# One signal for each of an expert's three weight matrices, waited for in every tile

**Profile.** The page is one execution under the profiler, slowest core; times in us unless marked ns, Lnnn a source line. Parts: engine busy times, 40 slices in busy tenths (PEclk is TensorE's granted clock), DMA queues, the critical chain, the costliest instruction groups (busy, mean ns, idle before and its releaser), DMA issues.

```text
span 1160.7 us, 19226 instructions
## 1 busy us (share of the span) xinstructions
PE 1024.2 (88%) x7030; PEld 617.7 (53%) x7031; DVE 569.4 (49%) x1332; ACT 346.8 (30%) x489; POOL 244.3 (21%) x277
## 2 busy tenths in 40 slices
PE   6899999967999976999995699999999999599980
PEld 1444444423677674455554366666666675366650
DVE  5655877875999984544556122222222222122224
ACT  3715666546544431123222011111111111011113
POOL 3000002131113111001101323232333333223230
PEclk9999999988999988999997799999999999799995
DMA  9821257530231324622225676987646479979938
GB/s 362 304 78 64 91 186 205 145 81 5 65 84 44 71 73 141 245 108 81 84 91 181 227 244 213 332 277 239 213 117 210 106 213 303 342 231 341 309 88 298
DMA packets 104627, 205.84 MB, mean 177 GB/s; under 512 B 9912, under 2 KB 39240, under 8 KB 104208
## 3 DMA queue, kind: packets, MB, share of 16 engines
q1 hardware_dynamic: 87280, 175.66, 43.8%
q0 software_dynamic: 14736, 28.66, 11.1%
q10 hardware_dynamic: 2576, 1.07, 0.5%
HBM read 171.49 MB, written 27.05 MB: 171 GB/s over the span
## 4 chain that ended last, share of the span: by engine, by line
PE 69%; DMA 13%; DVE 12%; ACT 3%; issue 2%; SPq 1%; POOL 0%; POOLq 0%; DVEq 0%; ACTq 0%
DMA arena<-w 10%; PE bank L1627 10%; PE bank L1654 10%; PE bank L1636 9%; PE bank L1401 6%; PE bank L1570 6%; PE bank L1393 6%; PE bank L1373 3%; PE bank L1431 3%; PE bank L1461 3%; PE bank L1525 2%; PE bank L1338 2%; DMA arena<-w_mod 2%; PE bank L1446 1%; PE bank L1448 1%
## 5 line engine op out<-in xcount | busy, mean ns | idle before, releaser
L823 ACT ACT_TABLE_LOAD x40 | 51.3, 1283 | 423.4 <-PE bank L1627 423.4
L1627 PE MATMUL bank<-arena 128*64 128x256 f32 x1280 | 148.5, 386 | 20.8 <-DMA arena<-w 19.5
L1296 DVE TENSOR_TENSOR arena<-arena,bank 128x128 f32<-128x128 f32 x80 | 23.0, 288 | 261.4 <-ACT arena L823 208.6
L1636 PE MATMUL bank<-arena 128*64 128x128 f32 x2560 | 146.6, 273 | 0.0
L1654 PE MATMUL bank<-arena 128*64 128x512 f32 x640 | 146.2, 598 | 0.0
L1636 PEld LDWEIGHTS bank<-arena 128*64 128x64 f32 x2560 | 142.5, 137 | 5.7
L1627 PEld LDWEIGHTS bank<-arena 128*64 128x64 f32 x1280 | 93.3, 139 | 86.9 <-issue 45.9
L1570 PE MATMUL bank<-arena 128*128 128x512 f32 x256 | 113.3, 596 | 1.5 <-DVE arena L1151 1.5
L575 POOL DMA_INDIRECT arena<-normed_tokens,arena x42 | 42.9, 1022 | 292.5 <-DVE arena L1273 259.7
L1654 PEld LDWEIGHTS bank<-arena 128*64 128x64 f32 x640 | 42.4, 136 | 75.2 <-issue 75.2
L1461 PE MATMUL bank<-arena 128*128 128x512 f32 x128 | 63.4, 644 | 17.1 <-ACT arena L677 10.1
(11 more groups left out here) (293 smaller groups left out, 1429.8 us busy)
## 6 DMA issues: line engine op xcount, KB each, us to landing
arena<-w SPq DMA_DIRECT2D x48, 2048.0 KB, 16.8
arena<-w_mod SPq DMA_DIRECT2D x16, 1024.0 KB
arena<-w_mod SPq DMA_DIRECT2D x4, 2048.0 KB, 9.6
arena<-arena SPq DMA_DIRECT2D x16, 288.0 KB, 3.8
arena<-x SPq DMA_DIRECT2D x2, 2048.0 KB, 15.3
arena<-w_in SPq DMA_DIRECT2D x2, 2048.0 KB, 20.6
arena<-w_out SPq DMA_DIRECT2D x4, 1024.0 KB, 13.4
arena<-x SPq DMA_DIRECT2D x8, 512.0 KB, 4.1
```

The source lines that it names most:

```text
L823: A(sl, banks[0][:, 0:2 * HC], ACT.Silu).then_inc(S4["sl_ready"], 1)
L1627: mm = nc.tensor.matmul(banks[0][TT * g:TT * g + TT, 0:2 * HC], x_block(k), ew1[s_][:, k, 2 * HC * g:2 * HC * g + 2 * HC], start=(k == 0), ...
L1636: mm = nc.tensor.matmul(banks[1 + c][TT * g:TT * g + TT, 0:HC], x_block(k), ew3[s_][:, k, f0:f0 + HC], start=(k == 0), stop=(k == KD - 1))
```

**Starting point.**

- time, median of 3: 1162.74 us (1161.52 to 1163.13)
- the profiled execution: 1162.25 us, span 1160.7 us
- PE busy: 1024.2 us (88%)
- PE weight load busy: 617.7 us (53%)
- DVE, ACT, POOL busy: 569.4, 346.8, 244.3 us
- chain of waits: PE, DMA, DVE: 69%, 13%, 12% of the span
- products L1627, L1636, L1654 busy: 148.5, 146.6, 146.2 us
- DMA moved: 205.84 MB, 177 GB/s over the span

**Reference program.**

```python
def hier_moe(h, w_group, b_group, w_router, b_router, w1, w3, w2):
    ...
    gates = jnp.einsum('tk,tke->te', weights,
                       jax.nn.one_hot(expert_id, N_EXPERTS, dtype=F32)).astype(h.dtype)
    out = jnp.zeros_like(t)
    for e in range(N_EXPERTS):
        hid = jax.nn.silu(t @ w1[e]) * (t @ w3[e])     # w1, w3: 1024 x 512
        out = out + gates[:, e:e + 1] * (hid @ w2[e])  # w2: 512 x 1024
    return out.reshape(shp)

x = x + ga2 * hier_moe(hm, ...)
return rmsnorm(x, final_g)
```

**Change tried.** Each slot gets three semaphores, one for each matrix. The wait ahead of an expert's tiles is now for W1 alone. Inside every tile, TensorE waits for W3 ahead of the product that reads it, and for W2, followed by an `alone`, ahead of that product. The conditions under which loads start, their order and their sizes are as before. To have semaphores for this, four others are merged into existing ones: `pad_zero` at the start of the kernel, and `ss5_ready`, `ms5_ready` and `sd5_ready` of the last normalization, which now counts on from 8 in the semaphores of the normalization before.

```diff
+        dm_w3 = [sem(f"dm_w3_{i}") for i in range(2)]
+        dm_w2 = [sem(f"dm_w2_{i}") for i in range(2)]
...
             def load_expert(e, s_):
                 one = lambda v: v[:, bass.ds(e, 1)].rearrange("p e k f -> p (e k) f")
                 sp.dma_start(ew1[s_], one(w1v)).then_inc(dm_w[s_], 16)
-                sp.dma_start(ew3[s_], one(w3v)).then_inc(dm_w[s_], 16)
-                sp.dma_start(ew2[s_], one(w2v)).then_inc(dm_w[s_], 16)
+                sp.dma_start(ew3[s_], one(w3v)).then_inc(dm_w3[s_], 16)
+                sp.dma_start(ew2[s_], one(w2v)).then_inc(dm_w2[s_], 16)
...
-                    pe.wait_ge(dm_w[s_], 48 * (ep + 1))
+                    pe.wait_ge(dm_w[s_], 16 * (ep + 1))
                     alone(pe)
                     with pe.Fori(a, b) as n:
...
                         mm.then_inc(S4["h1_job"], 1)
 
+                        pe.wait_ge(dm_w3[s_], 16 * (ep + 1))
                         pe.wait_ge(S4["hid_ready"], 1 + 2 * n)
...
                         nc.tensor.transpose(banks[4][:, 0:2 * TT], hid[:, HC:2 * HC], ident).then_inc(S4["ht_job"], 1)
 
+                        pe.wait_ge(dm_w2[s_], 16 * (ep + 1))
+                        alone(pe)
                         pe.wait_ge(S4["y_evac"], 1 + 2 * n)
...
                     if j:
-                        act.wait_ge(S5["ss5_ready"], j)
-                    A(junk5, xf[:, j], ACT.Square, accum_out=ss5[:, j:j + 1]).then_inc(S5["ss5_ready"], 1)
+                        act.wait_ge(S3["ss3_ready"], CH + j)
+                    A(junk5, xf[:, j], ACT.Square, accum_out=ss5[:, j:j + 1]).then_inc(S3["ss3_ready"], 1)
```

More of the change, by code:

```diff
@@ L321, in program @@
         dm_xt = [sem(f"dm_xt{i}") for i in range(2)]
-        pad_zero, pad_ready = sems("pad_zero", "pad_ready")
+        pad_ready = sem("pad_ready")
         dm_scat, dm_tab, dm_res, dm_h2, dm_ga2, dm_pad = sems("dm_scat", "dm_tab", "dm_res", "dm_h2", "dm_ga2", "dm_pad")
@@ L327, in program @@
         dm_w = [sem(f"dm_w{i}") for i in range(2)]
+        dm_w3 = [sem(f"dm_w3_{i}") for i in range(2)]
+        dm_w2 = [sem(f"dm_w2_{i}") for i in range(2)]
         dm_xg, dm_y, dm_gf, dm_seat = sems("dm_xg", "dm_y", "dm_gf", "dm_seat")
         dm_fin = [sem(f"dm_fin{i}") for i in range(CH)]
-        names5 = ("ss5_ready", "ms5_ready", "sd5_ready", "o_ready")
+        names5 = ("o_ready",)
         S5 = {n: sem(n) for n in names5}
@@ L458, in _ @@
                 if j == CH - 1:
-                    sp.dma_start(ew3[0], w3v[:, 0]).then_inc(dm_w[0], 16)
+                    sp.dma_start(ew3[0], w3v[:, 0]).then_inc(dm_w3[0], 16)
                 sp.wait_ge(S3["h2_ready"], 2 * j + 2)
@@ L464, in _ @@
             sp.wait_ge(S3["lg_job"], CH)
-            sp.dma_start(ew2[0], w2v[:, 0]).then_inc(dm_w[0], 16)
+            sp.dma_start(ew2[0], w2v[:, 0]).then_inc(dm_w2[0], 16)
             def load_expert(e, s_):
@@ L828, in _ @@
                     if j:
-                        act.wait_ge(S5["ss5_ready"], j)
-                    A(junk5, xf[:, j], ACT.Square, accum_out=ss5[:, j:j + 1]).then_inc(S5["ss5_ready"], 1)
+                        act.wait_ge(S3["ss3_ready"], CH + j)
+                    A(junk5, xf[:, j], ACT.Square, accum_out=ss5[:, j:j + 1]).then_inc(S3["ss3_ready"], 1)
                 if j:
-                    act.wait_ge(S5["ms5_ready"], j)
-                    A(rstd5[:, j - 1:j], ss5[:, j - 1:j], ACT.Sqrt).then_inc(S5["sd5_ready"], 1)
+                    act.wait_ge(S3["ms3_ready"], CH + j)
+                    A(rstd5[:, j - 1:j], ss5[:, j - 1:j], ACT.Sqrt).then_inc(S3["sd3_ready"], 1)
         ROUND = 1.5 * 2.0 ** 23
@@ L957, in _ @@
             me.wait()
-            nc.vector.memset(padt, 0.0).then_inc(pad_zero, 1)
+            me.did(nc.vector.memset(padt, 0.0))
             dve.wait_ge(ints_ready, 2)
-            dve.wait_ge(pad_zero, 1)
+            me.wait()
             nc.vector.tensor_copy(padt[:, :, 0::2], padi).then_inc(pad_ready, 1)
@@ L1318, in _ @@
             for j in range(CH):
-                dve.wait_ge(S5["ss5_ready"], j + 1)
-                v.tensor_scalar(ss5[:, j:j + 1], ss5[:, j:j + 1], 1.0 / D, EPS, ALU.mult, ALU.add).then_inc(S5["ms5_ready"], 1)
-                dve.wait_ge(S5["sd5_ready"], j + 1)
+                dve.wait_ge(S3["ss3_ready"], CH + j + 1)
+                v.tensor_scalar(ss5[:, j:j + 1], ss5[:, j:j + 1], 1.0 / D, EPS, ALU.mult, ALU.add).then_inc(S3["ms3_ready"], 1)
+                dve.wait_ge(S3["sd3_ready"], CH + j + 1)
                 did(v.reciprocal(rstd5[:, j:j + 1], rstd5[:, j:j + 1]))
```

**Predicted.** TensorE was taken to set the pace in the expert stage, except where weights land late. Gains 6.9 + 8.6 + 1.5 = 17.0 us, less 3.6, give 13.4: 1162.7 - 13.4 = 1149.3 us, range 1142 to 1158.

**Outcome.** Faster: a run takes 1.4% less time than it did.

The kernel after the change takes 1145.53 us (1143.71 to 1147.27), before it 1162.93 us in the same comparison: the ratio is 0.9859, interval 0.9847 to 0.9871. The medians differ by 17.4 us, and the ratio stands for 16.4 us of 1162.93. The profiled execution has a span of 1143.5 us against 1160.7. PE is busy for 1023.7 us against 1024.2, and the queues move the same 205.84 MB: what is gone is idle time. In the chain of waits the DMA share falls from 13% to 5%.

What follows compares the result with a forecast made beforehand.

Steps and rivals of the forecast that it cites:

- the head start: In the expert stage, TensorE starts up to 7.75 us earlier against the landing of W2; gross gain 17.0 us.
- The short waits vanish: Four of TensorE's five waits for expert weights, taken as under 3 us each, all go: 6.9 us.
- Of the long wait of 12.6 us some 8.6 go: At TensorE's longest weight wait, W1 then costs nothing, W3 and W2 about 2 us each: 8.6 us go.
- 1.5 us of the slow product behind it: The product after the longest wait took 5.20 instead of 3.45 us; 1.5 us of that counted as gain.
- The forecast's own limit for one wait: A tile reads W2 7.75 us after its start, so TensorE starts at most 7.75 us earlier against its landing.
- The loads keep up when they start earlier: Expert loads take 22.25 us and an expert of two tiles 22.7, so the queue just keeps up.
- The added instructions cost 0.09 us a tile, 3.6 us in all: Two more waits and a signal per expert tile, mainly ahead of the W2 product: 40 x 0.09 = 3.6 us lost.
- The rival: Added instructions break TensorE's stream at both places, 0.5 us per tile or 20 us: 1165.7 us; slower had chance 0.06.

**Why the prediction was right.**

The forecast was 1149.3 us, in a range of 1142 to 1158; measured were 1145.53 us. It had the mechanism, the head start, and the waits that it shortens; it charged 3.6 us for added instructions that cost nothing, and that is nearly all of its miss. The main cause of the gain is the head start: TensorE reads W1 3.45 us before W3 and 7.75 us before W2, the queue lands them in that order, 11.1, 16.8 and 22.4 us from issue by the median (11.5, 16.9 and 22.5 us at the expert where TensorE waits longest), and TensorE no longer waits for the last of the three before it begins. Waits for weights fell from 19.5 us in five places to 2.9 us in three. With everything of the change kept but all three signals waited for ahead of the expert, the kernel took 1161.6 us, ratio 1.0005 to the kernel before (0.9995 to 1.0014); with the order of the loads turned round, so that W1 lands last, 1160.97 us, ratio 0.9995 (0.9984 to 1.0006).

Point by point:

- **The short waits vanish (forecast 6.9 us).** Right, and slightly short: 1.48 + 2.33 + 1.37 + 1.71 = 6.9 us went, and with them 0.2 us each at the product behind, which had taken 3.67 instead of 3.45 us, mostly because it could not begin over the end of the product before it; 7.7 us in all.
- **Of the long wait of 12.6 us some 8.6 go, and 1.5 us of the slow product behind it (10.1 us).** Close: 9.3 us, but partly by luck. The forecast's own limit for one wait is 7.75 us, the time between the first read and the last, so 8.6 us was too much for the wait alone, and with the 1.75 us of the slow product only some 9.5 us was to be had. It also took W1 and W3 to land near 996 and 1003 us of the trace before; by the delays from issue measured after the change it would have been 998.2 and 1004.1 us. The waits in the tile were forecast as 0, 2 and 2 us for W1, W3 and W2 and came out as 0.35, 2.24 and 0.29 us. The W2 product can't start before W2 has landed, 22.5 us from issue, and that fixes the end of the tile: the W3 product took 5.38 instead of 3.66 us at a lower granted clock (0.68 instead of 1.00), and that only took the place of a wait for W2: in the kernel with the wait for W2 written twice the same product took 3.71 us, and a wait of 2.07 us for W2 followed. This error of 0.8 us and that of the short waits cancel.
- **The loads keep up when they start earlier.** Right: behind this tile no wait for weights is left. The reason given, a load of 22.25 us against 22.7 us for an expert of two tiles, is too short: from the first issue of an expert's load to the landing of W2 it was 23.6 us. It suffices because W1 landed 17.7 us from its issue at the latest, and W2, at most 23.7 us from its own, is read 7.75 us after the tile's start.
- **The added instructions cost 0.09 us a tile, 3.6 us in all.** This is the step that failed: they cost nothing. The W2 product starts 0.20 us behind the start of the last transpose before and after the change, a tile takes 11.34 us in both, and with the head start taken away the added instructions left a ratio of 1.0005, at most 1.6 us. The forecast read the 0.20 us as the price of the two waits that stood there, and charged more instructions in proportion. But TensorE's sequencer had time to spare at that place. That it had is shown by the runs; what filled it is left open. It can be the transposes still queued ahead of the product, or the wait for VectorE's copy of the transposed rows, which ended 0.15 us ahead of the product both before and after the change. With the pair, the wait for W2 and the addition to a semaphore that nobody waits for, written twice the gap was 0.25 us, with five pairs 0.71 us, and the kernel took 1148.11 and 1165.51 us. So a pair that is exposed costs (0.71 - 0.25) / 3 = 0.15 us, more than was forecast, and the first is free only because it fits. If each pair costs the same, 0.10 us was left behind the first, and 0.25 us ahead of it.
- **The rival: the added instructions break TensorE's stream at both places, 0.5 us per tile, and the kernel is slower.** It didn't come about with one pair; that five pairs cost 0.5 us a tile and give 1165.5 us, against 1165.7 us in the rival's sum, is a coincidence of size.

The Trainium skill, "Advanced Engine Details and Errata", section "Sequencer and Instruction Queues", describes a sequencer that reads instructions and pushes those of the engine into a queue, so that it can be ahead of the engine. The traces are in keeping with it: one pair leaves the gap of 0.20 us as it was, and five stretch it to 0.71.

Could one shared semaphore have served, with TensorE waiting for its first 16 only? The Trainium skill, "DMA: Bandwidth & Descriptors", section "Why a DMA increments its semaphore by 16 and not by 1", says no: the engines finish on their own, and while two transfers share a semaphore a count of 16 doesn't tell that the first has landed whole. No run here shows that; it is the reason to take the change with three semaphores and not with one.

How the gain divides: with W3 awaited ahead of the expert and W2 in the tile the kernel took 1149.84 us, ratio 0.9900 (0.9883 to 0.9916). The signal of W2, the last to land and the last to be read, brings 11.6 us by the ratio, 14.3 us by the traces. That of W3 adds 2.7 us by the traces and 4.8 us by the ratios, whose intervals are too wide to settle it (1.4 to 8 us).

**What to carry to other kernels.**

Where one wait covers several transfers that are read one after the other, split it, provided that they land in the order in which they are read; the head start can save, per wait, at most the time between the first read and the last, here 7.75 us, and no more than the wait itself (and what a clock that fell in a long wait costs behind it: the long wait gave 9.3 us, 1.75 of them from a product that had run at 5.20 instead of 3.45 us). Before charging a wait in a loop, look at the gap where it will stand: if the sequencer has time to spare there, it can be free. Here the first pair of wait and semaphore addition cost nothing, the second 0.05 us and each further one 0.15 us. In the trace an unchanged gap between two products is a better witness for that than any count of instructions.

**What the runs showed of the hardware.**

The granted clock fell after a wait in one run and not after an equal one in another. In the kernel after the change TensorE waited 2.24 us for W3; in the stretch of the wait the granted clock was 1.00 and in that of the product behind it 0.68, a mean between the two levels of 1.2 and 2.4 GHz, and the product took 5.38 us. With the wait for W2 written twice it waited 2.24 us at the same place, and the clock stayed at 1.00. First the stretches of the kernel after the change (stretch, us, then busy time of each engine, granted clock, DMA share, GB/s):

```profile
997.36:999.60 2.24, 0.01 (x1) 0.00 (x0) 0.00 (x0) 1.67 (x2) 0.00 (x0) 1.00 1.04 388
999.60:1005.00 5.40, 5.39 (x65) 5.23 (x66) 0.29 (x1) 0.00 (x0) 0.00 (x0) 0.68 1.05 360
```

Then those of the kernel with the wait for W2 written twice:

```profile
999.92:1002.16 2.24, 0.00 (x2) 0.01 (x1) 0.00 (x0) 1.67 (x2) 0.00 (x0) 1.00 1.06 388
1002.16:1005.80 3.64, 3.64 (x64) 3.47 (x65) 0.29 (x1) 0.00 (x0) 0.00 (x0) 1.00 1.06 333
```

In the second kernel the faster product gained nothing: a wait of 2.07 us for W2 followed it. In the kernel before, after 12.57 us of waiting, the product behind took 5.20 us at a granted clock of 0.70, and after waits of 1.37 to 2.33 us it took 3.67 us. Why 2.24 us of idling lowered the clock in one run and not in the other is left open.
